# Sharing the columns of a triangular solve between GpSimd and VectorE

## What was changed

GpSimd's substitution now covers columns 0 to 9 of `Tb` alone (`EARLY` = 10). Columns 10 to 30 are done by the new `late_columns` on VectorE, in steps 11 to 30, two to five steps at a time between the half steps of attention. VectorE has a product buffer of its own, and `block_out` also waits for VectorE's own steps. The place of `block_out` in VectorE's program is as before.

```diff
--- before.py
+++ after.py
@@ -767,6 +767,7 @@
 
 CH = 64
 GROUPS = 5
+EARLY = 10
 KEYS_W = 10 * P
 
 
@@ -814,7 +815,7 @@
         nwT = st.sb("nwT", [P, 2, 2, 8, CH])
         NB = st.sb("NB", [P, 32, 32])
         Tb = st.sb("Tb", [P, 32, 32])
-        prod = st.sb("prod", [P, 256])
+        prod, prod_late = st.sb("prod", [P, 256]), st.sb("prod_late", [P, 110])
         betaT = st.sb("betaT", [P, 32])
         RD = st.sb("RD", [P, 2, 4, 2, PR])
         eg = st.sb("eg", [P, 2, 3, 32])
@@ -1617,11 +1618,12 @@
                 def substitute(lo, hi):
                     for i in range(lo, hi):
                         n = 31 - i
-                        x = prod[:, 0:i * n].rearrange("p (c r) -> p c r", r=n)
+                        m = min(i, EARLY)
+                        x = prod[:, 0:m * n].rearrange("p (c r) -> p c r", r=n)
                         pool.wait_ge(own, step.n)
-                        pool.tensor_tensor(x, wide(Tb[:, 0:i, i], n), NB[:, i + 1:32, i].unsqueeze(1).to_broadcast([P, i, n]), ALU.mult).then_inc(own, step())
+                        pool.tensor_tensor(x, wide(Tb[:, 0:m, i], n), NB[:, i + 1:32, i].unsqueeze(1).to_broadcast([P, m, n]), ALU.mult).then_inc(own, step())
                         pool.wait_ge(own, step.n)
-                        pool.tensor_tensor(Tb[:, 0:i, i + 1:32], Tb[:, 0:i, i + 1:32], x, ALU.add).then_inc(own, step())
+                        pool.tensor_tensor(Tb[:, 0:m, i + 1:32], Tb[:, 0:m, i + 1:32], x, ALU.add).then_inc(own, step())
 
                 def mask(g, i):
                     pool.wait_ge(E_a, halves[g][i] + 2)
@@ -1680,8 +1682,20 @@
                     dve.wait_ge(own, step.n)
                     dve.tensor_copy(Tb[:].rearrange("p c r -> p (c r)")[:, 0:32 * 32:33], betaT[:]).then_inc(sub_in, 1)
 
+                def late_columns(lo, hi):
+                    for i in range(lo, hi):
+                        m, n = i - EARLY, 31 - i
+                        x = prod_late[:, 0:m * n].rearrange("p (c r) -> p c r", r=n)
+                        dve.wait_ge(own, step.n)
+                        if i == EARLY + 1:
+                            dve.wait_ge(sub_in, g + 2)
+                        dve.tensor_tensor(x, wide(Tb[:, EARLY:i, i], n), NB[:, i + 1:32, i].unsqueeze(1).to_broadcast([P, m, n]), ALU.mult).then_inc(own, step())
+                        dve.wait_ge(own, step.n)
+                        dve.tensor_tensor(Tb[:, EARLY:i, i + 1:32], Tb[:, EARLY:i, i + 1:32], x, ALU.add).then_inc(own, step())
+
                 def block_out(g, quads):
                     dve.wait_ge(sub_done, g + 2)
+                    dve.wait_ge(own, step.n)
                     for q in quads:
                         c = 32 * (q % 2)
                         rows, cols = Tb[quad(q)].rearrange("p c i -> p i c"), Tb[quad(q)]
@@ -1825,15 +1839,22 @@
                         gla_scaled(h)
                         first_latents(9)
                         first_latents(10)
+                        late_columns(11, 13)
                         attend(at)
                         gla_masked(h)
+                        late_columns(13, 15)
                         attend(at + 1)
+                        late_columns(15, 18)
                         attend(at + 2)
                         gla_state(h, 0)
+                        late_columns(18, 21)
                         attend(at + 3)
                         gla_state(h, 1)
+                        late_columns(21, 24)
                         for i in range(at + 4, at + 9):
                             attend(i)
+                            if i < at + 6:
+                                late_columns(24 + 4 * (i - at - 4), min(28 + 4 * (i - at - 4), 31))
                         block_out(g, (0, 1))
                         attend(at + 9)
                         attend(at + 10)
@@ -1854,13 +1875,19 @@
                         attend(at)
                         attend(at + 1)
                     if g == 1:
+                        late_columns(11, 14)
                         attend(at + 2)
+                        late_columns(14, 17)
                         attend(at + 3)
                         gla_masked(h)
+                        late_columns(17, 20)
                         attend(at + 4)
+                        late_columns(20, 23)
                         attend(at + 5)
+                        late_columns(23, 27)
                         attend(at + 6)
                         gla_state(h, 0)
+                        late_columns(27, 31)
                         attend(at + 7)
                         gla_state(h, 1)
                         h = halves[g][1]
@@ -1879,17 +1906,23 @@
                             attend(i)
                     if g > 1:
                         read_state(k, 2)
+                        late_columns(11, 13)
                         attend(at + 2)
                         write_state(k, 2)
+                        late_columns(13, 16)
                         attend(at + 3)
                         gla_masked(h)
                         read_state(k, 3)
+                        late_columns(16, 19)
                         attend(at + 4)
                         write_state(k, 3)
+                        late_columns(19, 22)
                         attend(at + 5)
                         gla_state(h, 0)
+                        late_columns(22, 26)
                         attend(at + 6)
                         gla_state(h, 1)
+                        late_columns(26, 31)
                         h = halves[g][1]
                         gla_scaled(h)
                         attend(at + 7)
```

## The computation

```python
m = jnp.einsum('bnihk,bnjhk->bnhij', k_beta, k) * jnp.exp(jnp.where(strict, diff, -jnp.inf))
eye = jnp.broadcast_to(jnp.eye(CHUNK, dtype=jnp.float32), m.shape)
t_inv = lax.linalg.triangular_solve(m, eye, left_side=True, lower=True, unit_diagonal=True)
u = jnp.einsum('bnhij,bnjhv->bnihv', t_inv, v * beta[..., None])
w = jnp.einsum('bnhij,bnjhk->bnihk', t_inv, k_beta * jnp.exp(g)[..., None])
```

```python
s = jnp.einsum('bqhd,bkhd->bhqk', qi, k).astype(jnp.float32) * scale
p = jax.nn.softmax(s, axis=-1).astype(v.dtype)
return jnp.einsum('bhqk,bkhd->bqhd', p, v)
```

## The kernel as it stood

| what | value |
|---|---|
| median of 3 runs | 4834.12 us (4826.48 to 4836.43) |
| profiled execution | 4828.48 us, span 4826.4 us |
| PE busy | 4047.1 us, 84% |
| VectorE (DVE) busy | 2191.7 us, 45% |
| ScalarE (ACT) busy | 994.2 us, 21% |
| GpSimd (POOL) busy | 973.7 us, 20% |
| GpSimd multiplies of the solve, L1622 | 300, 182.7 us busy, mean 609 ns |
| the same by size | 128x30: 387 ns; 128x130: 502 ns; 128x240: 745 ns |
| GpSimd adds of the solve, L1624 | 300, 163.7 us busy, mean 546 ns |
| row maxima of attention, L1778 | 72, 88.8 us busy, mean 1233 ns |

### Its profile

One profiled execution on the slowest core, in us unless ns is written; L12 is line 12 of the kernel. 1 busy time (PEld: TensorE's weight loads), 2 busy tenths in 40 slices (PEclk: granted clock), 3 DMA queues, 4 the chain that ended last, 5 costly groups with the idle time before them and its releaser, 6 DMA issues. The chain is left out here.

```text
span 4826.4 us, 84581 instructions
## 1 busy us (share of the span) xinstructions
PE 4047.1 (84%) x34010; PEld 3165.5 (66%) x34010; DVE 2191.7 (45%) x4945; ACT 994.2 (21%) x1930; POOL 973.7 (20%) x1020
## 2 busy tenths in 40 slices
PE   5999768787769999999569997788868699999993
PEld 3444556665439999999444444566654499999993
DVE  3334165554555444444433332655536544444444
ACT  2233234333110000000123322433331100000001
POOL 0035044442210010000000440444412101000000
PEclk9999888788879999999779998887879799999997
DMA  7465323321538989998564654233224299988994
GB/s 256 161 225 189 90 62 86 75 47 43 183 110 239 269 247 256 261 258 254 159 229 150 232 182 102 62 72 72 56 74 157 99 271 260 261 254 256 263 260 154
DMA packets 822396, 836.63 MB, mean 173 GB/s; under 512 B 91800, under 2 KB 667352, under 8 KB 815868
## 3 DMA queue, kind: packets, MB, share of 16 engines
q1 hardware_dynamic: 740540, 711.23, 49.3%
q10 hardware_dynamic: 69856, 80.89, 5.0%
q0 software_dynamic: 11616, 38.94, 3.5%
HBM read 698.83 MB, written 132.10 MB: 172 GB/s over the span
## 5 line engine op out<-in xcount | busy, mean ns | idle before, releaser
L2341 PE MATMUL ffn_hb<-ffn_xT,ffn_w 128*128 128x144 f32 x8192 | 1092.1, 293 | 64.9 <-issue 52.3
L2341 PEld LDWEIGHTS ffn_hb<-ffn_xT,ffn_w 128*128 128x128 f32 x8192 | 1057.7, 196 | 73.7 <-issue 58.1
L442 PE MATMUL front_acc<-front_w,front_xmT 128*128 128x512 f32 (+2 forms) x2304 | 873.9, 539 | 26.5 <-DVE front_xmT L635 25.4
L442 PEld LDWEIGHTS front_acc<-front_w,front_xmT 128*128 128x128 f32 x2304 | 436.7, 191 | 450.2 <-issue 433.1
L2349 PE MATMUL ffn_acc<-ffn_hT,ffn_w 128*128 128x144 f32 x4096 | 548.8, 287 | 0.0
L2349 PEld LDWEIGHTS ffn_acc<-ffn_hT,ffn_w 128*128 128x128 f32 x4096 | 520.2, 190 | 0.8
L2389 ACT ACTIVATE ffn_en<-ffn_hb 128x144 f32<-128x144 f32 x256 | 74.6, 291 | 1574.0 <-PE ffn_hb L2341 1574.0
L2488 DVE TENSOR_TENSOR ffn_hT<-ffn_en,ffn_hb 128x144 f32<-128x144 f32 x256 | 77.8, 304 | 604.9 <-ACT ffn_en L2389 604.4
L2273 POOL DMA_INDIRECT ffn_xe<-scratch_xhat,ffn_g_idx x34 | 34.6, 1019 | 1469.0 <-DVEq L2443 1469.0
L2062 PE MATMUL mixer_acc<-mixer_wout,mixer_oT 128*128 128x512 f32 x576 | 254.3, 600 | 0.0
L2412 DVE TENSOR_SCALAR_CACHE_REDUCE ffn_junk<-ffn_row,ffn_pair 128x128 f32<-128x128 f32 (+2 forms) x324 | 245.5, 758 | 6.5 <-DVE ffn_yp L2461 5.1
(11 more groups left out here) (316 smaller groups left out, 5290.1 us busy)
## 6 DMA issues: line engine op xcount, KB each, us to landing
ffn_w<-in_w_e SPq DMA_DIRECT2D x768, 512.0 KB, 6.4
x_res<-in_w_mod SPq DMA_DIRECT2D x32, 1024.0 KB, 5.3
x_res<-scratch_proj SPq DMA_DIRECT2D x36, 768.0 KB, 6.5
scratch_proj<-front_out ACTq DMA_DIRECT2D x90, 256.0 KB, 2.1
ffn_row<-scratch_affT SPq DMA_DIRECT2D x36, 576.0 KB, 6.5
front_w<-in_w_mod SPq DMA_DIRECT2D x8, 2048.0 KB, 9.1
front_w<-in_w_in ACTq DMA_DIRECT2D x8, 2048.0 KB, 10.4
scan_qk<-scratch_qkv SPq DMA_DIRECT2D x16, 1024.0 KB, 10.1
```

Source lines behind the costliest of these rows:

```text
L442: mm = pe.matmul(acc[:, U % 2, 0:size], xmT[:, k, t * P:(t + 1) * P], w[:, n % 2, k, 0:size], start=k == 0, stop=k == KD - 1)
L2341: mm = pe.matmul(hb[:, b, i * CAP:(i + 1) * CAP], w[:, r, k, :], xT[:, s, k, :], start=k == 0, stop=k == KD - 1)
```

## On the chip

The edit cost 0.6% of the run time.

The changed kernel takes 4864.27 us (median; 4853.39 to 4865.59), the kernel before 4834.12 us. The ratio is 1.006, with a 95% interval of 1.0044 to 1.0077: 21 to 37 us slower. The profiled execution took 4865.59 us, its span is 4863.1 us, 36.7 us over that of before.

What follows compares the result with a forecast made beforehand. The bound was taken to be the ring of attention between TensorE, ScalarE and VectorE. About seven groups of ten at 6 to 8 us each give about 50 us: 4834 + 50 = 4884 us, range 4838 to 4935.

Steps and rivals of the forecast that it cites:

- Nothing waits for the solve.: Group 2: GpSimd's solve ends 7.3 us before VectorE's first transpose out of it, so relieving GpSimd gains nothing by itself.
- A gain would need the shorter GpSimd operations to free VectorE's others, a few us at most.: On VectorE: its other operations, freed by shorter GpSimd ones, give a few us at most; chance of faster 0.05.
- 0.5 to 0.6 us per operation, 20 to 24 us per solve.: On VectorE each of 40 dependent carried operations per solve takes 0.5 to 0.6 us beside GpSimd, 20 to 24 us.
- The carried columns overrun the idle time by about 7 us, in seven groups of ten.: VectorE, group 2: 22 us of work overruns 9.4 us of idle time and some 5 us behind by about 7 us.
- the forecast's way to no loss: On VectorE: operations cost 0.25 us, 10 us per solve fit the idle time, kernel takes 4837 us; within 0.2% 0.14.
- TensorE has no later place to win that back.: TensorE runs in order, so the overrun stays lost: 6 to 8 us in each of about seven groups.

## Afterwards

### Why the prediction was right, and where its steps missed

The forecast was 50 us slower, with a range of 4838 to 4935 us; measured were 30 us, 4864 us. The direction and the mechanism hold and the time lies in the range, but several of its steps miss, and their errors partly cancel. That the sum came this near is luck in part.

**The main cause.** TensorE waits longer for VectorE, because the carried operations, 40 per solve, stand in VectorE's program between and ahead of the sums of the GLA state. TensorE's matmuls waited 46.1 us for that tile before and 81.0 us after, while TensorE's busy time in the two scans stayed at 970 and 972 us. About 10 us of the growth took the place of a wait for a DMA. All of TensorE's waits for VectorE together grew by 36 us, its idle time in the scans by 34. The sums come late and are not slower themselves: their last multiply took 558 ns before and 428 after.

Taking the change apart gives its two parts. With GpSimd's solve shortened and nothing carried (columns 10 to 30 left unsolved), the kernel took 4820.2 us where the kernel before took 4829.1, a gain of 9 us; the changed kernel lost 30 us, so the carried columns cost about 39. With GpSimd's solve left out, the same carried columns cost 15 us (4825.7 against 4810.6). The other 24 us go with GpSimd solving at the same time: 377 ns per carried operation in place of 265, and 131 us of VectorE's busy time added in place of 103. Each of these differences has an interval of 5 to 8 us either way, so the 24 is uncertain by some 12, by an estimate from these intervals. The cost grows more than the time does; that the first part of the time falls into idle time is a reading that no run takes apart.

**"Nothing waits for the solve."** Right. A solve shorter by 7 us in each of ten groups gave 9 us in all, not 50 to 70, and no solve at all gave 18. In the changed kernel the finished solve of group 2 lies 17.4 us before its first use.

**"A gain would need the shorter GpSimd operations to free VectorE's others, a few us at most."** VectorE's others did get shorter, and the gain was larger than forecast: 9 us (the interval of the ratio, 0.997 to 0.9991, is 4 to 14 us). That the one made the other is not shown, as in the traces TensorE's waits for VectorE fell by 2 us only and its busy time, at the same work, by 12. The last multiply of the state sum fell from 558 to 470 ns as GpSimd's solve got shorter, and to 425 ns without a solve. The multiply, with both inputs in SBUF, gets slower beside GpSimd; the row maximum, one input, keeps its mean, 1233 ns beside the full solve and 1234 without any. The Trainium skill, "SBUF — State Buffer", section "Who interferes with whom", states that a VectorE instruction with two SBUF inputs contends with a GpSimd instruction that reads SBUF, and that a tensor_reduce does not on this chip: these rows agree with both. One row does not show it: the second of a pair of 128x64 operations, told below, kept its time although both its inputs lie in SBUF.

**"0.5 to 0.6 us per operation, 20 to 24 us per solve."** This step failed in size: 0.38 us on average, 15.1 us per solve. The estimate took a price that held in the middle of the solve, where carried operations start some 0.56 us apart in group 2, for all 40. The early ones meet small GpSimd operations, and GpSimd's own shrink under the change and end while VectorE still carries: the last ten in group 2 came 0.26 us apart. (The operations have 20 to 110 elements, not 1 to 110.)

**"The carried columns overrun the idle time by about 7 us, in seven groups of ten."** The forecast set 22 us of work against some 14 us of idle time per solve, as if all of it could be filled; that failed. In group 2 the last maximum of the solve came 5.1 us later, near the forecast, but not by this sum: 15.1 us of work against 9.4 and 5 us of idle time would have left 0.7. Of the 9.4 us only 6.1 were used, as a gap takes only the work that stands next in VectorE's program. The kernels without GpSimd's solve show the same: there the carried columns took 10.6 us per solve, less than that idle time, which was the forecast's way to no loss, and still cost 15 us in all; in the profiled executions 2.9 and 3.3 us of it lie in group 2. So a price that was too high made up for idle time that was counted too fully. Summed over the five groups of a layer the step failed too: groups 0, 2 and 3 lost 0 to 2.2 us each, and only groups 1 and 4 lost 6.4 to 6.8.

**"TensorE has no later place to win that back."** This step failed. Group 2 was 3.1 us late at the first use of its solve and 0.2 us late at the next solve. The windows view of the stretch between, before and after:

```profile
891.80:959.90 68.10, 53.46 (x1122) 43.44 (x1126) 39.66 (x47) 24.84 (x41) 16.74 (x13) 0.75 0.32 72
```
```profile
902.93:968.13 65.20, 50.45 (x1167) 40.99 (x1168) 40.22 (x47) 24.70 (x41) 16.72 (x13) 0.82 0.33 76
```

The granted clock there was 0.82 in place of 0.75, and TensorE was 3.0 us less busy with the same work. In group 1 the reverse happened: the clock over the group was 0.85 before and 0.77 after in the first layer, with 6 us more of busy time. Over both scans that cancels (970 and 972 us busy), so in this pair of executions the clock moves the loss from group to group and adds next to nothing.

That a wait of TensorE of over 2 us ahead of group 1's GLA transposes brings the loss by way of the clock was a tempting theory. One kernel speaks for it: without any solve, group 1 took 118.2 us behind a wait of 2.22 us in one layer and 110.8 behind 0.56 in the other. Against it stands the trace of the kernel with GpSimd's solve shortened and nothing carried: waits of 2.22 and 2.27 us, and groups of 112.1 and 112.4 us. So does that of the kernel with three memsets ahead of the GLA scaling of group 1: waits of 4.06 and 4.07 us, and the group only 2.0 and 2.4 us longer, though that kernel as a whole took 9 us more. What decides how long the clock stays low there is not shown.

What stays open: how the 30 us divide among the groups. With columns carried in group 0 alone the kernel took 5 us more, in group 1 alone 10 us more; the others were not tried alone.

### What to carry to other kernels

Before moving work off an engine, look at who waits for its result: a solve that ends 7 us before its first use has nothing to give. Look next at who waits for the engine that gets the work: VectorE was busy 45% of the time, but its idle gaps were 1 to 5 us each, among sums that TensorE wanted next, and even 10.6 us of carried work per solve, less than the 14 us of gaps counted in one group, cost 15 us in all. Price a chain of dependent small operations beside GpSimd by what such operations cost there already, at each stage of GpSimd's work, and judge a change by the sum over a stage, since a single group moved by 7.5 us with the clock.

### What the runs showed of the hardware

Two dependent chains of tensor_tensor, one on GpSimd and one on VectorE, did not slow each other alike. VectorE's operations went from 265 to 377 ns on average, and up to 0.66 us in the middle of the solve of group 2. GpSimd's operations kept their times for the most part: its busy time over the program was 897.8 us with its shortened solve alone and 901.0 with VectorE's chain beside it, and its multiplies of 130 elements took 491 and 499 ns.

Not every VectorE operation with two inputs in SBUF got slower. Of a pair of 128x64 operations, the first, which waits for VectorE's work before it, took 369 ns on average in the kernel before and 226 without any solve; the second, which follows the first without a wait, took 217 and 219.

TensorE's granted clock fell to half (1.2 of 2.4 GHz) or stayed full in the same stretch of the same program, in two layers of one execution of the kernel without any solve: a mean granted clock of 0.53 and 1.00, 86 and 195 matmul instructions in the first 18 us of a group, and 7.5 us between the groups' lengths. TensorE had waited 2.22 us at the start of the stretch in the first and 0.56 in the second. In another kernel, with a shortened solve, it had waited 2.22 us there too and the mean clock was 0.91.
